# Three experts' rows scattered by a 0/1 matrix instead of two, the other rows fetched one expert sooner, half of their sum on ScalarE and Pool

### Which function is being tuned?

```python
def moe(h, w_router, router_bias, w_gate_up, w_down):
    combine = route(h, w_router, router_bias)        # two of 16 experts for each token, weights sum to 1
    out = jnp.zeros_like(h)
    for e in range(N_EXPERTS):
        g, u = jnp.split(jnp.einsum('bsd,df->bsf', h, w_gate_up[e]), 2, axis=-1)
        y = jnp.einsum('bsf,fd->bsd', jax.nn.silu(g) * u, w_down[e])
        out = out + combine[..., e:e + 1] * y
    return out

x = x + g2 * moe(h2, w_router, router_bias, w_gate_up[l], w_down[l])
return rmsnorm(x, final_g)
```

### Which lines change?

The first 13 experts are stored and gathered instead of the first 14. The gathers wait for the store of expert 12 instead of 13, and as before for the gate-up of expert 14. Expert 13 joins 14 and 15: its slot weights, its split and its 0/1 matrix. The 0/1 matrices are made in Pool's turn for expert 5, as twelve comparisons of 128x128, in the space of yT, instead of two of 128x512 behind the loop. ScalarE scales the lower experts' rows in place, Pool adds them to x_sb, and VectorE adds only the higher ones. In the final norm VectorE scales all four tiles. Scatter products go from 32 to 48.

```diff
-        GATHERED = E - 2
-        spread_hot = high[:, KD * T:KD * T + D].rearrange("p (i t) -> p i t", i=2)
+        GATHERED, LAST = E - 3, 3
+        spread_hot = [yT_hot[:, at:at + T] for at in (2 * D, 2 * D + T, D + 2 * P)]
...
# Pool, in the loop over experts
-                if e >= 2:
+                if 2 <= e < GATHERED + 2:
                     store(e - 2)
                 if e == 5:
                     pool.wait_ge(idx_ok, len(BATCHES))
                     pool.wait_ge(wslot_pe, 1)
                     step(G.tensor_copy(idx_last, idx_main[:, GATHERED:E]))
-                    iota(iota_tok, [[1, T]], 0, 0).then_inc(pool_order, 1)
-                    done[0] += 1
+                    for t in range(NT):
+                        step(G.tensor_scalar(idx_col[:, :, t], idx_last, float(1 - t * P), None, ALU.add))
+                    for i in range(LAST):
+                        for t in range(NT):
+                            G.tensor_scalar(spread_hot[i][:, t * P:(t + 1) * P], iota_1[:], idx_col[:, i, t:t + 1], None,
+                                            ALU.is_equal).then_inc(spread_ok, 1)
...
             for i in range(2):
-                pool.wait_ge(stored[i], 16 * (E // 2 - 1))
+                pool.wait_ge(stored[i], 16 * ((GATHERED + 1 - i) // 2))
             pool.wait_ge(zero_in, 32)
             pool.wait_ge(piece_pe, 12 * (E - 2) + 4)
...
             rows_of(1, slot_main, held_rows, lambda t: fetched[t])
-            pool.wait_ge(piece_pe, first_piece(GU, E - 1) + KD)
-            pool.wait_ge(pool_order, done[0])
-            for i in range(2):
-                G.tensor_scalar(spread_hot[:, i, :], iota_tok, idx_last[:, i:i + 1], None, ALU.is_equal).then_inc(spread_ok, 1)
+            for t in range(NT):
+                pool.wait_ge(low_scaled, t + 1)
+                G.tensor_tensor(x_sb[:, t, :], x_sb[:, t, :], y_low[t], ALU.add).then_inc(low_added, 1)
...
-            pool.wait_ge(final_in, 16)
-            for t in range(1, NT, 2):
-                pool.wait_ge(all_rows, 2 * t + 2)
-                G.tensor_tensor(res[t], x_sb[:, t, :], final_bc, ALU.mult).then_inc(scaled_ok, 1)
...
# ScalarE, behind the loop
+            def scale_low(t):
+                act.wait_ge(tile_moved[t], 32)
+                nc.scalar.activation(y_low[t], y_low[t], ACT.Copy, scale=combine[:, 0, t:t + 1]).then_inc(low_scaled, 1)
...
             rows_high(0)
+            for t in range(NT):
+                scale_low(t)
             rows_high(1)
+            rows_high(2)
...
-            for t in range(1, NT, 2):
-                act.wait_ge(fin_rstd, t // 2 + 1)
-                act.wait_ge(scaled_ok, t // 2 + 1)
-                for h in range(2):
-                    part = res[t][:, h * HALF:(h + 1) * HALF]
-                    nc.scalar.activation(part, part, ACT.Copy, scale=stat[:, 2, t:t + 1]).then_inc(res_act, 1)
...
# VectorE, behind the loop
+            dve.wait_ge(wslot_pe, 1)
+            link(V.tensor_reduce(w_slot, bank[7][:, 6 * E:6 * E + 3 * LAST].rearrange("p (e i) -> p e i", i=3), AX_X, ALU.add))
             hidden_low(E - 2)
-            rows(E - 3, 1, 8 * (E - 4))
+            weighted_rows(0)
...
-            def held_rows(t):
-                dve.wait_ge(tile_moved[t], 32)
-                combine_rows(t, 0)
+            def high_rows(t):
+                dve.wait_ge(low_added, t + 1)
                 dve.wait_ge(fetched[t], 32)
                 combine_rows(t, 1)
...
-            weighted_rows(0)
+            weighted_rows(1)
             rows_low(0)
-            held_rows(0)
-            held_rows(1)
-            weighted_rows(1)
             rows_low(1)
-            held_rows(2)
-            held_rows(3)
+            weighted_rows(2)
+            rows_low(2)
+            for t in range(NT):
+                high_rows(t)
...
             last_rows(3)
             final_root(0)
+            final_rows(0)
             final_stat(1)
-            final_rows(0)
+            final_rows(1)
             final_root(1)
             final_rows(2)
+            final_rows(3)
...
# TensorE, behind the loop
-            pe.wait_ge(spread_ok, 2)
-            pe.wait_ge(tail_low, 2)
+            pe.wait_ge(spread_ok, LAST * NT)
+            for i in range(LAST - 1):
+                pe.wait_ge(tail_low, 2 * i + 2)
+                for t in range(NT - 1):
+                    scatter(i, t)
+            pe.wait_ge(tail_rows, 2 * LAST)
+            for i in range(LAST - 1):
+                scatter(i, NT - 1)
+            pe.wait_ge(tail_low, 2 * LAST)
             for t in range(NT):
-                if t == NT - 1:
-                    pe.wait_ge(tail_rows, 4)
-                scatter(0, t)
-            pe.wait_ge(tail_low, 4)
-            for t in range(NT):
-                scatter(1, t).then_inc(scatter_pe, 1)
+                scatter(LAST - 1, t).then_inc(scatter_pe, 1)
```

More of the change, by code:

```diff
@@ L62, in hybrid_block @@
         work = sb("work", [P, 2 * F])
+        yT_at = -(-nc.sbuf_base // 32) * 32
         yT = sb("yT", [P, KD, T])
+        yT_hot = nc.alloc_sbuf_tensor_at("yT_hot", [P, KD * T], F32R, offset=yT_at)
         acc = sb("acc", [P, 2, D])
@@ L97, in hybrid_block @@
                  + [mixbuf[:, D + i * NT * E:D + (i + 1) * NT * E] for i in range(LONG)])
[L98 to L101, removed]
         m_low, m_high, rank, counts = route[12], route[13], route[15], route[17][:, 0:E]
         tail = mixbuf[:, D + LONG * NT * E:2 * D]
+        GATHERED, LAST = E - 3, 3
+        w_tok = route[18][:, 0:2 * NT * LAST].rearrange("p (i t e) -> p i t e", i=2, t=NT)
+        w_part = route[14][:, NT * E // 2:NT * E // 2 + NT * LAST * 3 // 2].bitcast(BF16).rearrange("p (t e i) -> p t e i", t=NT, e=LAST)
+        w_slot, idx_last = tail[:, 4 * E:4 * E + LAST], tail[:, 4 * E + LAST:4 * E + 2 * LAST]
+        idx_col = tail[:, 5 * E:5 * E + LAST * NT].rearrange("p (e t) -> p e t", e=LAST)
         combine = tail[:, 0:2 * NT].rearrange("p (i t) -> p i t", i=2)
@@ L119, in hybrid_block @@
         hidT = [part[:, KD * T + D:].rearrange("p (k j) -> p k j", k=KF) for part in (high, low)]
-        over_hidT = yflat[:, 2 * D:2 * D + F].rearrange("p (k j) -> p k j", k=KF)
+        over_hidT = mixbuf[:, 0:F].rearrange("p (k j) -> p k j", k=KF)
         squares = yT[:, :, 0:P]
@@ L130, in hybrid_block @@
         xselT = [part[:, KD * T:KD * T + D].rearrange("p (k j) -> p k j", k=KD) for part in (high, low)]
-        GATHERED = E - 2
-        spread_hot = high[:, KD * T:KD * T + D].rearrange("p (i t) -> p i t", i=2)
-        tail_part = [[chunk_high[2 * i], chunk_high[2 * i + 1]] for i in range(2)]
+        spread_hot = [yT_hot[:, at:at + T] for at in (2 * D, 2 * D + T, D + 2 * P)]
         hidT_last = [low[:, KD * T + i * F:KD * T + (i + 1) * F].rearrange("p (k j) -> p k j", k=KF) for i in range(2)]
-        iota_tok = yflat[:, 2 * D + F:2 * D + F + T]
+        by_halves = lambda ap: [ap[:, h * HALF:(h + 1) * HALF] for h in range(2)]
+        tail_part = [[by_halves(high[:, KD * T:KD * T + D]), [part[:, KD * T + D:KD * T + D + HALF] for part in (high, low)]],
+                     [by_halves(chunk_high[2]), by_halves(chunk_high[3])],
+                     [by_halves(chunk_high[0]), by_halves(chunk_high[1])]]
         zero_row = mixbuf[0:1, 0:D]
@@ L191, in hybrid_block @@
         o_gathered, o_stored, o_order, o_seen, o_added = (sem("over_" + n) for n in ("gathered", "stored", "order", "seen", "added"))
-        all_rows, fin_stat, fin_sq, fin_root, fin_rstd, res_ok, res_act, scaled_ok, out_in = (
-            sem(n) for n in ("all_rows", "fin_stat", "fin_sq", "fin_root", "fin_rstd", "res_ok", "res_act", "scaled_ok", "out_in"))
+        all_rows, fin_stat, fin_sq, fin_root, res_ok, out_in = (
+            sem(n) for n in ("all_rows", "fin_stat", "fin_sq", "fin_root", "res_ok", "out_in"))
         weights_ok, part_ok, wslot_pe, zero_in = (sem(n) for n in ("weights_ok", "part_ok", "wslot_pe", "zero_in"))
-        spread_ok, tail_rows, tail_high, tail_low, scatter_pe = (
-            sem(n) for n in ("spread_ok", "tail_rows", "tail_high", "tail_low", "scatter_pe"))
+        low_scaled, low_added, spread_ok, tail_rows, tail_high, tail_low, scatter_pe = (
+            sem(n) for n in ("low_scaled", "low_added", "spread_ok", "tail_rows", "tail_high", "tail_low", "scatter_pe"))
         again = sem("again")
@@ L381, in _ @@
                     sp.dma_start(y_dram[row:row + P, :], gate_bc[:, :]).then_inc(filled, 16)
-                for row in (GATHERED * P + 1, MAIN - P):
-                    sp.dma_start(y_dram[row:row + P - 1, :], gate_bc[0:P - 1, :]).then_inc(filled, 16)
+                for row in range(GATHERED * P + 1, MAIN - 1, P):
+                    n = min(P, MAIN - 1 - row)
+                    sp.dma_start(y_dram[row:row + n, :], gate_bc[0:n, :]).then_inc(filled, 16)
                 with sp.Fori(0, n_over) as o:
@@ L395, in _ @@
                 t, h = n // 2, n % 2
```

(89 more changed lines are left out.)

### What did one profiled run look like?

One profiled execution on the slowest core, in us unless ns is written; L12 is line 12 of the kernel. 1 busy time (PEld: TensorE's weight loads), 2 busy tenths in 40 slices (PEclk: granted clock), 3 DMA queues, 4 the chain that ended last, 5 costly groups with the idle time before them and its releaser, 6 DMA issues.

```text
span 553.7 us, 6557 instructions
## 1 busy us (share of the span) xinstructions
PE 477.5 (86%) x2299; PEld 383.2 (69%) x2299; DVE 473.3 (85%) x469; ACT 318.0 (57%) x417; POOL 182.9 (33%) x175
## 2 busy tenths in 40 slices
PE   0369999999899981789999999999999999999560
PEld 0347777777677751667788888888888888888450
DVE  1975689997777887869999999999999999999796
ACT  5535332232425363467687878778787878777033
POOL 3015445575454302459960112101020100003802
PEclk9998999999999997689999999999999999999985
DMA  8999904756945444287899999999999999957704
GB/s 320 411 382 376 389 9 166 290 209 249 384 180 199 184 145 162 80 336 262 325 319 403 413 412 411 410 412 412 413 410 412 412 412 411 411 205 259 258 12 152
DMA packets 47143, 166.36 MB, mean 300 GB/s; under 512 B 3568, under 2 KB 4112, under 8 KB 47120
## 3 DMA queue, kind: packets, MB, share of 16 engines
q1 hardware_dynamic: 40608, 143.47, 67.5%
q0 software_dynamic: 6304, 22.06, 10.6%
q10 hardware_dynamic: 208, 0.54, 0.2%
HBM read 154.52 MB, written 11.54 MB: 300 GB/s over the span
## 4 chain that ended last, share of the span: by engine, by line
PE 69%; DVE 17%; DMA 3%; issue 3%; POOL 3%; ACT 2%; DVEq 0%; SPq 0%; POOLq 0%; ACTq 0%
PE bank L1519 44%; PE bank L1433 14%; PE bank L1475 5%; DVE acc L895 4%; PE bank L1509 3%; POOL low L442 2%; DVE x_sb L1278 2%; DVE ring_low L998 2%; DMA ring<-in_w_ada_dram 2%; DVE low L1004 1%; POOL ring L563 1%; DVE yT L1149 1%; PE bank L1542 1%; PE bank L1458 1%; DMA ring<-y_rows,slot_main 1%
## 5 line engine op out<-in xcount | busy, mean ns | idle before, releaser
L1519 PE MATMUL bank<-ring_low,high 128*128 128x512 f32 x376 | 118.1, 396 | 0.0
L998 DVE TENSOR_TENSOR ring_low<-ring,low 128x2048 fp32r<-128x2048 f32 x48 | 108.3, 2284 | 0.0
L998 DVE TENSOR_TENSOR ring_low<-ring,high 128x2048 fp32r<-128x2048 f32 x48 | 108.3, 2283 | 0.0
L733 ACT ACTIVATE high<-ring 128x1024 fp32r<-128x1024 f32 x96 | 97.2, 1057 | 10.8 <-PE bank L1519 10.6
L733 ACT ACTIVATE low<-ring 128x1024 fp32r<-128x1024 f32 x96 | 97.1, 1056 | 8.3 <-PE bank L1519 5.9
L1519 PEld LDWEIGHTS bank<-ring_low,high 128*128 128x128 f32 x376 | 71.5, 190 | 15.5
L895 DVE SCALAR_TENSOR_TENSOR acc<-ring,c_act,acc 128x1024 f32<-128x1024 f32 x48 | 74.1, 1544 | 8.4 <-DMA ring<-in_w_ada_dram 4.6
L1519 PE MATMUL bank<-high 128*128 128x512 f32 x192 | 62.3, 406 | 5.8 <-issue 3.0
L442 POOL TENSOR_TENSOR low<-ring,high 128x512 fp32r<-128x512 f32 x32 | 49.9, 1561 | 50.9 <-ACT high L638 50.9
L1519 PE MATMUL bank<-low 128*128 128x512 f32 x200 | 61.8, 389 | 0.0
L1519 PE MATMUL bank<-high,low 128*128 128x512 f32 x192 | 60.1, 395 | 0.0
(11 more groups left out here) (222 smaller groups left out, 748.8 us busy)
## 6 DMA issues: line engine op xcount, KB each, us to landing
ring<-in_w_gate_up_dram SPq DMA_DIRECT2D x32, 2048.0 KB, 14.5
ring<-in_w_down_dram SPq DMA_DIRECT2D x16, 2048.0 KB, 14.2
ring<-in_w_ada_dram SPq DMA_DIRECT2D x8, 2048.0 KB, 9.6
ring<-in_w_ada_dram SPq DMA_DIRECT2D x8, 1024.0 KB, 16.1
ring<-in_w_in_dram SPq DMA_DIRECT2D x8, 1024.0 KB, 15.1
y_rows<-acc POOLq DMA_DIRECT2D x14, 512.0 KB, 7.0
ring<-in_w_out_dram SPq DMA_DIRECT2D x2, 2048.0 KB, 7.9
x_sb<-in_x_dram SPq DMA_DIRECT2D x4, 512.0 KB, 4.9
```

The lines of the kernel that those rows point to most:

```text
L733: nc.scalar.activation(to, ring_k[slot_of(kind, e, odd, k // 4)][:, k % 4, :], ACT.Copy).then_inc(piece_high, 1)
L998: V.tensor_tensor(two(low_k[slot][:, k:k + 2, :]), two(ring_k[slot][:, k:k + 2, :]), as_f32(pair_high[at]), ALU.subtract).then_inc(pair_lo ...
L1519: last = mm(bank[to + h][:], left[a][:, k, :], w[:, h * HALF:(h + 1) * HALF], start=k == 0 and q == 0, stop=k == (KD if kind == GU else KF ...
```

### How fast was the old version?

| | us |
|---|---|
| median of 3 runs (lowest, highest) | 556.55 (556.13, 557.61) |
| profiled execution: its own time, its span | 555.36, 553.7 |
| busy in the span: PE, DVE, ACT, POOL | 477.5, 473.3, 318.0, 182.9 |
| one expert in the loop, from gate-up to gate-up of the next (461.90 to 479.64 in the chain) | 17.7 |
| last down products of expert 15 begin | 519.27 |
| down weights of expert 15, from issue to landing | 9.1 |
| ScalarE's wait for them, which ends at 506.10 | 2.13 |
| one row store (expert 12 or 13), from issue to landing | 6.8 |
| one gather of 512 KB of rows, from issue to landing, median | 5.7 |
| last scaled tile begins, end of the span | 548.01, 553.7 |

### Did it help?

Change in run time: -0.43%.

| | us |
|---|---|
| before, median of 9 runs (lowest, highest) | 556.67 (555.76, 558.43) |
| after, median of 9 runs (lowest, highest) | 554.67 (552.61, 555.82) |
| ratio after to before, 95% interval | 0.9957 [0.9941, 0.9973] |
| profiled execution after: its own time, its span | 555.69, 554.1 |

The kernel became faster by 0.43% of the time before, which is 2.4 us by the ratio (the two medians are 2.0 us apart). The two profiled executions do not show it in their spans (553.7 and 554.1 us): the one of after is 1.6 us behind already at the same block of 24 matmuls of the first projection (at 56.53 instead of 54.90 us), in a part that the change does not touch.

A forecast was written before the change was run, and what follows sets the result against it. TensorE was taken to bound the kernel up to the last expert, then a serial tail of gathers, VectorE sums, scatter products and final norm. Terms: -8 + 3.5 = -4.5 us, giving 552.0 us; range 547.5 to 557.

The forecast's parts named there:

- this part even: Final norm: loses Pool's product, which held a tiny VectorE operation 2.34 us, but VectorE takes over two tiles of 1.4 us.
- The last additions start about 8 us sooner: Tail behind the last expert: scatter products end near 530, so the last additions start about 8 us before their earlier 536.43.
- 3.5 us given back: Costs set against the 8 us: Pool's additions about +1.5, comparisons about +1, delayed last down weights about +1.
- The gathers can begin 17 us sooner and no longer end last: Gathers of stored rows: without expert 13's store they can begin near 490.6 instead of 507.63, and no longer end last.
- VectorE loses four sums of 1.3 us: VectorE's sums of gathered rows in the tail: four of eight, 1.3 us each, go away.
- Pool's additions beside the splits cost 1.5 us: Tail: four Pool additions of 2.35 us run beside VectorE's splits and sums, mutual blocking costing about +1.5 us.
- The gathers slow the last down weights, +1 us: Last down weights: gathers now share their DMA engines; ScalarE already waited 2.1 us; costs TensorE about +1 us.
- The comparisons in expert 5's turn, +1 us: Twelve small Pool comparisons fall in an expert where VectorE has 1 us to spare; about +1 us.
- The 8 us themselves: Tail: the forecast relief, last additions starting about 8 us sooner before the 3.5 us of costs.
- The strongest way to the other side: Before TensorE ends, comparisons and delayed weights cost 5 us each; blocked additions take the rest: 558.5 us; slower given 0.15.
- Its third item, the blocked additions: In the strongest way to the other side, Pool's and VectorE's blocked additions take the rest of the gain.

### Why was the prediction right about the direction, and wrong about where the gain comes from?

The forecast was 552.0 us, 4.5 us under the kernel before; measured were 554.67 us and a gain of 2.4 us. The direction and the range held. The account behind them did not.

**The main cause of the measured gain is the final norm.** The kernel before with nothing changed but the final norm (VectorE scales all four tiles, Pool and ScalarE none) took 553.86 us, ratio 0.9945 [0.9928, 0.9961]; the whole change has 0.9957 [0.9941, 0.9973]. The prediction had called this part even: Pool's product for the norm, which held a VectorE operation on 128x2 numbers for 2.34 us, goes, and VectorE takes over two tiles of 1.4 us. Both sides were mis-sized. Pool's other product had held a second such operation for 1.31 us, and after the change both take 0.17 us; together that is 3.3 us, and the first store of the output is issued 6.7 us behind the start of the last additions instead of 10.1. Giving VectorE the two tiles cost about 1 us of the end and not 2.8: from that first store to the end it is 8.3 us instead of 7.2. So the stretch from the last additions to the end fell from 17.3 to 15.0 us. No run took away Pool's products and ScalarE's scaling one by one; that it was Pool's products rests on the two operations that lasted until each of them ended.

**"The last additions start about 8 us sooner", with 3.5 us given back: failed.** Counted from the end of expert 14's gate-up they start 0.9 us later (46.7 instead of 45.9 us). The steps, one by one:

- *The gathers can begin 17 us sooner and no longer end last*: right. The first began 0.8 us behind that gate-up instead of 17.1 us, and the chain of waits holds no gather any more.
- *VectorE loses four sums of 1.3 us*: right in size. Four sums took 5.2 us; with them back on VectorE, eight took 10.5 us.
- *Pool's additions beside the splits cost 1.5 us*: this is the term that broke the sum. With the four additions left out (the lower experts' rows are then missing from the output) the ratio fell from 0.9957 to 0.9839 [0.9813, 0.9865], and the last additions began 6.5 us sooner than in the kernel after. Pool's additions ran from 517.74 to 529.53 us; four splits of VectorE, each with two operands in SBUF, took 10.1 us in that time and 2.65 us without the additions. The rows of expert 15 had to wait behind them. The prediction had the cause and mis-sized it: it put four additions of 2.35 us, 9.4 us in all, down with 1.5 us, and beside them the splits alone lost 7.4 us (the second took 2.86 us, 0.65 us being enough with Pool idle), on the path to the end. With the four sums given back to VectorE the kernel took 554.44 us, ratio 0.9949: handing them to Pool won nothing.
- *The gathers slow the last down weights, +1 us*: right in kind, too small. The load took 11.9 us from issue to landing (9.1 before), ScalarE waited 4.97 us for it (2.13 before), and the last down product of TensorE began 1.9 us later than before, counted from the common point (522.98 - 492.39 against 519.27 - 490.57). With the sums on VectorE and the gathers held back until these weights had landed, the load took 8.7 us, VectorE waited for no row, and the kernel took 550.90 us, ratio 0.9901, against 0.9949 with the sooner gathers. So the sooner fetch costs 2.7 us and brings nothing in that arrangement: VectorE came to its first sum only behind the splits of expert 15's rows, and no row was missing then.
- *The comparisons in expert 5's turn, +1 us*: did not come. Pool took 18.5 us for them, but the two experts during which it did took 35.4 us, and the same two 35.5 us in the kernel before.
- *The 8 us themselves*: near. Taking the measured costs off the measured shift leaves 0.9 - 6.5 - 1.9 = -7.5 us, an estimate, since it lets the costs simply add up. The relief had about the size forecast; the costs did not.

**The strongest way to the other side** named the comparisons and the delayed weights with 5 us each, and 558.5 us. Neither was that dear. Its third item, the blocked additions, was; the gain of the norm, which it did not have, covered that. That the time still fell inside the range is luck in this sense: a term called even paid for one that was four times too small.

**The account.** By the traces: final norm -2.3 us, everything ahead of it +0.9 us, hence -1.4 us (61.7 us from the common point to the end instead of 63.1); the ratios over the many runs give -2.4 us, the norm alone -3.1 us, so all the rest together +0.7 us, with intervals that overlap. Inside that rest, 5.3 us of VectorE's sums saved and 6.5 us of blocking nearly cancel. The kernel with the third scattered expert, the new norm, the sums on VectorE and the late gathers has 0.9901 and the new norm alone 0.9945: all that the change does ahead of the norm is then worth about 2.4 us, when neither Pool's additions nor early gathers come with it. That this is the third scattered expert is not shown. The kernel before had VectorE wait 3.92 us for a gathered row with the rows of expert 15 queued behind that wait, and TensorE wait 6.16 us for the 0/1 matrix that Pool made behind the gathers; with the sums put behind the last splits and the matrices made in expert 5's turn, both waits are gone.

The Trainium skill, "SBUF — State Buffer", section "Who interferes with whom", says that a VectorE instruction with two SBUF inputs contends with a GpSimd instruction that reads SBUF, and that one with at most one SBUF input does not, as long as it is not in a mode that uses both ports. The traces agree where Pool adds: the splits (two inputs in SBUF) took 0.65 us alone and up to 2.86 us beside Pool's additions, and the weighting of a row, whose tensor inputs are a PSUM bank and one SBUF tile, took 1.40 us for two at 518.83 us, beside an addition, as at 530.00 us, with Pool idle. Two rows lie outside that pair. Beside Pool's comparisons, which read SBUF too and take 1.5 us each, a split grew only from 2.28 to 2.42 us. And the operation held for 1.31 us in the norm before is a TENSOR_SCALAR with one tensor input; in which mode it ran no row shows. The Trainium skill, "Perfetto Trace Analysis", section "Optimizing Scalar/DVE Operations", says that moving work between VectorE and GpSimd might not help because they share a port; here it did not help: 0.9957 with the four sums on Pool and 0.9949 with them on VectorE, with intervals that overlap.

**What stays open.** With only the four gathers of the higher rows held back the load still took 12.9 us and the ratio was 0.9976. So four gathers that lead the load slow it as much as eight; why so few are enough was not measured. With all eight held back and Pool's additions kept, the kernel lost (1.0019), although the load took only 8.0 us: Pool's additions then ran back to back from 520.91 us, and one split took 9.84 us beside them. How much an addition on Pool costs depends on where it falls, and a better place for it was not tried. Nor was the order of VectorE's work alone, with expert 15's rows ahead of the gathered sums, tried in the kernel before.

### What carries over to other kernels?

Before work moves from VectorE to Pool, look at what VectorE does at that time: each of its operations with two SBUF operands may wait for Pool's whole instruction, and on the path that can cost nearly what Pool's work takes: here 6.5 us for additions of 9.4 us. Short instructions of Pool were cheap here: beside comparisons of 1.5 us a split of 2.28 us took 2.42. A tiny operation that takes microseconds in a profile is a wait, and it has to be priced when the other engine's work goes away. A transfer that can start sooner should start only if something waits for it: here it took its time from a load on which TensorE depended.

### What did the runs show of the hardware that was not expected?

A short VectorE operation can be held by more than one Pool instruction. With all gathers held back, a split of 0.68 us began 0.03 us ahead of four Pool additions that ran 9.26 us in a row (2.34 to 2.39 us each), and it took 9.84 us: VectorE was not served between two of them. In the kernel after the same additions and four splits took turns: all but the first split and the first addition, 2.8 to 2.9 us for a split and 2.8 us for an addition. What decides between the two patterns was not measured.

A load of 2 MB of weights took 8.0 to 9.1 us from issue to landing with no gather ahead of it, and 11.9 to 12.9 us with four or eight gathers of 512 KB issued from 5.5 us ahead of it on.
